# The passage into the second block: the order of sums, scalings, transposes and weight pieces between two stages of a two-block transformer kernel

### Which function is being tuned?

```
# end of first_block
y = (gelu(gate) * val) @ w_down            # 5632 -> 2048
x = x + rmsnorm(y, post_ffn_g)             # y * rsqrt(mean(y*y) + eps) * g
# beginning of second_block
h = rms_norm(x, g_mix)                     # x * rsqrt(mean(x*x) + eps) * g
proj = h @ w_in                            # q, k, v of 20 heads, then two gates
...
x = x + mixed @ w_out
x = x + square(relu(rms_norm(x, g_mlp) @ w_up)) @ w_down
```

### What was edited?

It has four parts. (1) On VectorE, `read_half` for half 1 comes before the additions of groups 2 and 3 of half 0; the mean of squares is a function of its own, `mean_square`, and comes three steps later; unit 2 is split before the low parts of group 2. ScalarE's order follows: unit 2, then `own(1)`, then `leading(0, 2)`. (2) GpSimd scales groups 0 and 1, ScalarE groups 2 and 3 (`scaled`), counted by a semaphore of its own. (3) The transposes of half 1 come before contraction blocks 13 and 15 of half 0 and 2 and 5 of half 1 of `in2`'s group 0; those of half 0 stay. (4) In `in2` a unit is split in two pieces of 1024 columns on ScalarE and VectorE, which wait for two landed parts or two counts of `hi_done`; SP's loads stay as they were.

```diff
-TURNS = (7, 9, 11, 13)
+TURNS = ((7, 9, 11, 13), ((0, 13), (0, 15), (1, 2), (1, 5)))
...
+        def in2_raw(at):
+
+            return raw8[:, at:at + 2, :].rearrange("p c (k n) -> p k c n", k=KPG)
...
-                pe.wait_ge(post_scaled, 4 * half + j + 1)
+                pe.wait_ge(post_scaled if j < 2 else post_scaled_act, 2 * half + j % 2 + 1)
...
-                        if half and kk in TURNS:
-                            turn_post(0, TURNS.index(kk))
+                        if half and kk in TURNS[0]:
+                            turn_post(0, TURNS[0].index(kk))
...
+                        if (half, kk) in TURNS[1]:
+                            turn_post(1, TURNS[1].index((half, kk)))
+
                         pe.wait_ge(h_ready, H_FROM["in2"] + KT * half + kk + 1)
-                        if not half and kk in TURNS:
-                            turn_post(1, TURNS.index(kk))
...
-                    for part in halves:
+                    for part in (0, 2):
                         j = st.piece(it, k, part) - st.pbase
-
-                        act.wait_ge(landed8[IN2_SLOT(j)], LANDED8[j])
-                        act.activation(dst[:, :, part, :], raw8[:, IN2_SLOT(j), :].rearrange("p (k n) -> p k n", k=KPG),
-                                       ACT.Copy).then_inc(hi_done, 1)
+                        at = IN2_SLOT(j)
+
+                        act.wait_ge(landed8[at], LANDED8[j])
+                        act.wait_ge(landed8[at + 1], LANDED8[j + 1])
+                        act.activation(dst[:, :, part:part + 2, :], in2_raw(at), ACT.Copy).then_inc(hi_done, 2)
...
+                def scaled(half):
+
+                    act.wait_ge(post_pow, half + 1)
+                    for j in range(2, 4):
+                        part = yT[:, half, 4 * j * P:4 * (j + 1) * P]
+                        act.activation(part, part, ACT.Copy, scale=rs[:, 2 + half:3 + half]).then_inc(post_scaled_act, 1)
...
                 own(0)
                 split(st, 0, 0)
+                scaled(0)
                 leading(0, 0)
                 split(st, 0, 1)
                 leading(0, 1)
+                split(st, 0, 2)
+                own(1)
                 leading(0, 2)
-                own(1)
-                split(st, 0, 2)
                 leading(0, 3)
                 split(st, 0, AHEAD)
+                scaled(1)
...
-                        dve.wait_ge(hi_done, st.piece(it, k, part) + 1)
-                        dve.tensor_tensor(l_w[:, :, part, :], raw8[:, IN2_SLOT(j), :].rearrange("p (k n) -> p k n", k=KPG),
-                                          h_w[:, :, part, :].bitcast(F32), ALU.subtract).then_inc(lo_done, 1)
+                        dve.wait_ge(hi_done, st.piece(it, k, part) + 2)
+                        dve.tensor_tensor(l_w[:, :, part:part + 2, :], in2_raw(IN2_SLOT(j)),
+                                          h_w[:, :, part:part + 2, :].bitcast(F32), ALU.subtract).then_inc(lo_done, 2)
...
                 read_half(0)
+                mean_square(0)
                 split(st, 0, 0)
                 add_post(0, 0)
                 add_post(0, 1)
                 lows(0, 0)
                 split(st, 0, 1)
                 lows(0, 1)
+                read_half(1)
                 add_post(0, 2)
+                split(st, 0, 2)
+                lows(0, 2)
+                mean_square(1)
                 add_post(0, 3)
-                lows(0, 2)
-                read_half(1)
-                split(st, 0, 2)
                 lows(0, 3)
                 split(st, 0, AHEAD)
...
-                    for j in range(4):
+                    for j in range(2):
                         part = yT[:, half, 4 * j * P:4 * (j + 1) * P]
                         pool.tensor_scalar(part, part, root, None, ALU.mult).then_inc(post_scaled, 1)
```

More of the change, by code:

```diff
@@ L487, in build @@
         mix_half, mix_turned = sem("mix_first_half"), sem("mix_turned")
-        post_sq, post_ms, post_pow, post_scaled, post_turned = (
-            sem(f"post_{n}") for n in ("squared", "ms", "pow", "scaled", "turned"))
+        post_sq, post_ms, post_pow, post_scaled, post_scaled_act, post_turned = (
+            sem(f"post_{n}") for n in ("squared", "ms", "pow", "scaled", "scaled_by_act", "turned"))
         x_half, sq6, fold6 = sem("x_half_added"), sem("x_half_squared"), sem("x_half_folded")
@@ L1912, in read_half, with mean_square @@
                     dve.tensor_tensor(dest, dest, token_banks(3)[half][:, :], ALU.add).then_inc(ev_done, 2)
+                def mean_square(half):
                     dve.wait_ge(post_sq, half + 1)
```

1 line of the change is left out of this document (removed).

### What does the profiler show before the change?

The page is one execution under the profiler, slowest core; times in us unless marked ns, Lnnn a source line. Parts: engine busy times, 40 slices in busy tenths (PEclk is TensorE's granted clock), DMA queues, the critical chain, the costliest instruction groups (busy, mean ns, idle before and its releaser), DMA issues.

```text
span 2521.0 us, 38233 instructions
## 1 busy us (share of the span) xinstructions
PE 2501.6 (99%) x13066; PEld 2134.5 (85%) x13066; DVE 1684.4 (67%) x2663; ACT 1226.2 (49%) x2144; POOL 276.3 (11%) x297
## 2 busy tenths in 40 slices
PE   9999999999999999999999999999999999999999
PEld 7888888888888888878888888888888888888888
DVE  7787889958885788576555554457575565665664
ACT  6656655434443444456566554445453443443442
POOL 0000215303330233040000000001100000000000
PEclk9999999999999999999999999999999999999999
DMA  7454545665555556646555456655465556555554
GB/s 245 159 169 162 168 134 191 194 211 183 188 193 194 186 187 192 206 125 205 183 179 177 155 175 194 196 187 198 153 216 192 192 184 200 187 197 189 187 194 134
DMA packets 197232, 463.75 MB, mean 184 GB/s; under 512 B 17482, under 2 KB 45166, under 8 KB 197102
## 3 DMA queue, kind: packets, MB, share of 16 engines
q1 hardware_dynamic: 196430, 459.91, 56.0%
q0 software_dynamic: 672, 2.11, 0.3%
HBM read 459.81 MB, written 2.14 MB: 183 GB/s over the span
## 4 chain that ended last, share of the span: by engine, by line
PE 83%; DVE 9%; issue 3%; ACT 3%; DMA 1%; DVEq 0%; SPq 0%; POOL 0%; ACTq 0%; POOLq 0%
PE G L845 46%; PE SB L845 34%; DVE wlo L1874 3%; PE MB L845 2%; DVE wlo L1863 1%; ACT y L1619 1%; ACT whi L1504 1%; DVE y L2130 1%; DMA raw<-in_in 1%; PE SB L1424 0%; DVE hS L1932 0%; DVE x L1924 0%; DMA x<-in_xT 0%; PE SB L1345 0%; DVE og L2213 0%
## 5 line engine op out<-in xcount | busy, mean ns | idle before, releaser
L1874 DVE TENSOR_TENSOR wlo<-raw,whi 128x1024 fp32r<-128x1024 f32 x446 | 546.3, 1265 | 81.6 <-ACT whi L1504 70.8
L845 PE MATMUL SB<-whi,hS 128*128 128x512 f32 x1728 | 546.8, 393 | 0.0
L845 PE MATMUL G<-hS,whi 128*128 128x512 f32 (+1 forms) x2240 | 534.5, 391 | 2.4 <-DVE hS L2331 1.2
L1871 DVE TENSOR_TENSOR wlo<-raw,whi 128x1024 fp32r<-128x1024 f32 (+1 forms) x304 | 352.1, 1199 | 262.1 <-ACT whi L1501 261.1
L1504 ACT ACTIVATE whi<-raw 128x1024 fp32r<-128x1024 f32 x446 | 449.0, 1051 | 127.9 <-PE SB L845 63.3
L845 PEld LDWEIGHTS G<-hS,whi 128*128 128x128 f32 x2240 | 409.6, 188 | 86.9 <-issue 3.4
L1501 ACT ACTIVATE whi<-raw 128x1024 fp32r<-128x1024 f32 (+1 forms) x304 | 298.7, 1029 | 352.7 <-PE SB L845 289.2
L845 PEld LDWEIGHTS SB<-whi,hS 128*128 128x128 f32 x1728 | 325.4, 188 | 67.2
L845 PE MATMUL SB<-wlo,hS 128*128 128x512 f32 x864 | 337.1, 390 | 0.0
L1605 ACT ACTIVATE tmp<-G 128x256 f32<-128x256 f32 x231 | 87.8, 380 | 503.9 <-PE G L845 503.9
L845 PE MATMUL G<-aS,whi 128*128 128x512 f32 x1248 | 300.3, 391 | 0.0
(11 more groups left out here) (237 smaller groups left out, 2281.4 us busy)
## 6 DMA issues: line engine op xcount, KB each, us to landing
raw<-in_up SPq DMA_DIRECT2D x304, 512.0 KB, 4.5
raw<-in_dn SPq DMA_DIRECT2D x216, 512.0 KB, 4.4
raw<-in_in SPq DMA_DIRECT2D x192, 256.0 KB, 3.6
raw<-in_in SPq DMA_DIRECT2D x64, 512.0 KB, 4.7
raw<-in_out SPq DMA_DIRECT2D x64, 512.0 KB, 4.4
raw<-in_mix SPq DMA_DIRECT2D x64, 512.0 KB, 4.0
raw<-in_mix SPq DMA_DIRECT2D x32, 384.0 KB, 3.7
raw<-in_in SPq DMA_DIRECT2D x32, 192.0 KB, 3.0
```

Source lines behind the costliest of these rows:

```text
L845: return pe.matmul(o, w, m, start=start, stop=stop, skip_group_check=half_first)
L1871: dve.tensor_tensor(group_weights(wlo, slot, half, depth(st, k)), group_raw(h0 % RAW_SLOTS, depth(st, k)), group_weights(whi, slot, half, ...
L1874: dve.tensor_tensor(wlo[:, slot, a * P:b * P], raw[:, h0 % RAW_SLOTS, 0:(b - a) * P], whi[:, slot, a * P:b * P].bitcast(F32), ALU.subtract ...
```

### How long did it take before?

| what | us |
|---|---|
| median of 3 runs (lowest, highest) | 2525.06 (2523.07, 2525.88) |
| the profiled execution, its own time | 2522.77 |
| its span | 2521.0 |
| TensorE, a matmul in flight | 2501.6 (99% of the span) |
| VectorE busy | 1684.4 (67%) |
| ScalarE busy | 1226.2 (49%) |
| GpSimd busy | 276.3 (11%) |

### Faster or slower?

About level: a run takes 0.20% more time than it did.

The changed kernel takes **2528.77 us** (median of 20 runs, 2526.71 to 2531.06). The kernel before, run beside it, takes 2523.43 us (20 runs, 2522.41 to 2525.88). The ratio is 1.0020, with a 95% interval of 1.0014 to 1.0026: 5.3 us slower. That is small, but the interval leaves 1 out, and the fastest run of the changed kernel is slower than the slowest of the other. The forecast was 2527.5 us, in a range from 2521.0 to 2532.5.

A forecast was written before the change was run, and what follows sets the result against it. TensorE is busy 2501.6 of 2521.0 us; in the passage, what counts is when VectorE is through. Terms +2.1 + 2.2 - 0.8 = +3.5 us, added to 2524.0, gave 2527.5 us, range 2521 to 2532.5.

The forecast's parts named there:

- Transposes later: Half 1's transposes behind block 12: TensorE waits 3.8 us there, VectorE waits for transposes; +2.1 us at half clock, else +0.6.
- Wider pieces, first units: Units 0 and 1 of in2: VectorE starts 0.42 us later, ending half 0's group 1 low parts at about 1093.2, not 1092.75.
- Scaling shared: ScalarE's scalings fill its holes at no cost; nobody waits for GpSimd's; one GpSimd scaling costs VectorE 0.4 us.
- Unit 4 ready 4.1 us after ScalarE begins it: Unit 4 beside GpSimd's folding: two turns instead of four, so ready after 4.1 us, not 5.5.
- Folding 15 to 16 us: GpSimd's folding of x squared after the squares, waiting on wider VectorE pieces: 15 to 16 us instead of 13.3.
- What gives some back: First head's transposes lose their 0.82 us wait, -0.8 us; half clock after unit 4 falls into the folding wait, costing nothing.
- The +2.2: TensorE waits before the 128x1 sums for GpSimd's folding, slowed by wider pieces: +2.2 us, other end -1.4.
- First head's transposes: TensorE's 0.82 us wait for VectorE there disappears because TensorE comes later relative to that chain: -0.8 us.
- The other 50 units: Later in2 units, 1151 to 1450 us: each ready 0.4 us later but hidden behind busy TensorE; taken as 0.
- paid twice: Rival: a second half-clock stretch after the wait for the folded sums; +6.9 us, 2531; chance 0.19.
- GpSimd not held up: Rival: wide pieces do not delay GpSimd's folding, TensorE resumes earlier at unit 4; -1.6 to -0.1, 2522.5 to 2524; chance 0.17.
- As built: Rival: VectorE has unit 3 ready by 1100.5, both TensorE waits and the half clock go; -9, 2515.5; chance 0.04.

The follow-up runs named there:

- e3: Changed kernel with half 1's transposes back before contraction blocks 7, 9, 11, 13 of half 0; 2527.17 us, ratio 1.0017.
- e6: Changed kernel with units 0 to 3 of in2 in four pieces of 512, later units in two of 1024; 2526.98 us, ratio 1.0015.
- e1: Changed kernel with all of in2's units again in four pieces of 512 on ScalarE and VectorE; 2524.57 us, ratio 1.0007.
- e2: Kernel before with only the pieces of 1024 in in2 added; 2528.03 us, ratio 1.0021.
- e7: Changed kernel with units 0 to 7 of in2 in four pieces of 512, the other 52 in two of 1024; 2527.51 us, ratio 1.0013.
- e12: Changed kernel with pieces of 512 on ScalarE and of 1024 on VectorE; 2529.84 us, ratio 1.0025.
- e13: Kernel before with only ScalarE's squares moved into its idle time; 2519.78 us, ratio 0.9984.
- e4: Changed kernel with GpSimd's folding in six steps, not ten, and 16 products of 128x1 on TensorE, not 4; 2528.09 us, ratio 1.0019.
- e10: Changed kernel with pieces of 512, squares spread over ScalarE's idle time, half 1's transposes before blocks 12, 14, 0, 3; 2519.53 us, ratio 0.9990.
- e5: Kernel before with GpSimd's folding in six steps, not ten, and 16 products of 128x1 on TensorE, not 4; 2527.69 us, ratio 1.0016.

### Why the prediction held, point by point

- **The size and the sign** were right: +3.5 us forecast, +4.4 in the profiled execution without the shift of the first block, +5.3 in the medians.
- **Transposes later** (+2.1 forecast): the squares start 1.9 us later. The mechanism is right, since e3, with the transposes back, starts them 1.6 us earlier. The make-up of the sum is half wrong, and that the errors cancel is luck. VectorE's wait of 1.50 us before half 1's first addition lies within the 1 to 2 forecast (1.03 at full clock). But the half clock that I took for the other 1.5 us didn't come in this execution (granted clock 1.00), and TensorE waited 3.06 us at block 12 and not 3.8. TensorE had itself come later to that block, by its wait in half 0. What came in the place of the half clock: unit 3 was ready 20.9 us after half 0's first transposes, where the working has 20.0, and VectorE's wait was 0.5 longer than the 1.03. Behind the later unit 3 are the wide units 0 to 3. They cost 1.5 us, as e6 shows by making them narrow.
- **Which terms were mis-sized there**: *Wider pieces, first units*, put at 0.4 us, and the sentence in *Scaling shared* that nobody waits for GpSimd's scaling any more. I had priced what a scaling takes from VectorE, and not what wide pieces take from the scaling: two last 1.6 us longer, with TensorE waiting 1.36 and VectorE 1.06 for it. The 0.4 us do not show where they were forecast: half 0's first addition starts 1.87 us after the transposes in the changed kernel and 1.88 in e1. e2 has the same two waits without sharing. What the half clock would have cost, e7 shows against e1, to which it is equal up to there: 1.8 us.
- **Unit 4 ready 4.1 us after ScalarE begins it**: 4.03. **Folding 15 to 16 us**: 16.17. TensorE was to be 3.6 us later at the sums than counted from unit 4 (1.4 + 2.2): 9.19 - 5.58 = 3.6. And the sums stand 13.28 us after ScalarE begins unit 4, where the working has 13.3. The wait itself shows as only 0.96 us, since the half clock after unit 4 eats into it, as *What gives some back* had it.
- **Which one is the cost?** The +2.2 came out as a time, but it isn't what narrow pieces would give back. e1's second column shows the snag: with narrow pieces that half clock alone costs 1.8 us, and the folding adds 1.8 (e6 less e1). Against it stands the earlier unit 4, -1.4. So of these 2.2 us e1 wins 0.4 (12.88 us for 13.28).
- **First head's transposes**, -0.8: -0.9 (14.20 for 15.09), and the wait is gone.
- **The other 50 units**, 0: this is wrong by **1.2 us** (359.43 for 358.20). The working had the delay, 0.4 us a unit, and called it hidden. I looked at whether TensorE would lack a unit, and not at who stands behind the unit in VectorE's order: there the delay reaches TensorE at four places.
- **The chances**: "paid twice" did not happen in the changed kernel, but did in e2 and e3 (sums at half clock, 16.8 to 17.0 us to the head for 14.2), so its 0.19 was not idle. Here the half clock after unit 4 had eaten the wait for the sums down to 0.96 us. In e12, where 1.86 us were left of it, the clock fell a second time (15.82 us to the head). "GpSimd not held up" is ruled out by 16.17 us. "As built" is ruled out by the wait of 3.06 us. VectorE had unit 3 ready 20.92 us after the first transposes, before 20.36: with wide pieces the order gained nothing. With narrow ones it did (19.42 in e1), and the later transposes took that back.
- **Two slips in the working** change nothing: 1099.6 + 1.2 + 1.05 is 1101.85 and not 1101.95, and 3.4 + 2.7 + 3.4 us in the last case make 9.5, thus 2514.5.

The Trainium skill (SBUF — State Buffer, SBUF: two separate sides) has the pair of ports taken exclusively by whichever operation starts first, and for its whole length. For two operations with two SBUF inputs the trace agrees: folding step and residue strictly alternate, and a residue's length sets the step's wait (13.2 us for pieces of 512, 16.2 for 1024). The same section limits it to VectorE operations that have two SBUF inputs or a two-port mode. e13 agrees there too: beside the folding the low parts, with two SBUF inputs, take three times their time, and the additions, which read one input from an accumulator bank, take 1.11 us as ever. For GpSimd's scaling beside pieces of 512 the trace differs from the rule, as said in the prediction: a scaling costs VectorE 0.4 us and not its whole length.

### What carries over to other kernels?

Before making pieces wider to save fixed cost, look at three things: which engine takes turns with the piece (here GpSimd), what small work stands behind the unit, and how close the second engine follows the first, since it can only begin after the first wide piece. Work that only needs an early input (here squares) belongs into the idle time ahead of the critical handoff and not directly before it; one such move gave 4.0 us here, where the reordering on three engines gave nothing that shows. And a wait near the length at which the clock has fallen before may or may not be followed by a fall: price it from both sides.

### What did the runs show of the hardware?

- **The same wait, with and without a fall of the clock.** Waits of 3.06 to 3.17 us at block 12 were followed by clock 1.00 in the changed kernel, e1 and e6 and by 0.50 in e4, e7 and e10. The wait of 3.39 us at block 7 was followed by a fall in the kernel before and in e13, and by none in e5, which is the kernel before up to there (TensorE's row and the window of the earlier trace rows, clock 1.00):

```profile
1100.35 0.63 PE L906 MATMUL G<-cs,y 128*128 128x128 f32 x4 [3.39 <-issue]
...
1099.50:1106.40 6.90, 4.32 (x25) 3.45 (x25) 6.43 (x15) 3.80 (x11) 6.90 (x4) 1.00 0.80 262
```

  So the length of the wait doesn't decide it in this range. The Trainium skill (TensorE: Matmul & The Clock Gate, What's actually happening) calls the watching free-running, and these runs agree. Waits of 3.6 us and more at unit 4 or at block 12 all had a fall behind them (e12's 3.60 the shortest), which cost 1.4 to 1.9 us at unit 4; those of 1.2 to 2.73 us at unit 4 had none. But a wait of 1.86 us before the sums, in e12, had one.
- **A fall that costs nothing.** e5 ran the stretch after block 7 at full clock and the kernel before at half, yet the squares start 31.17 and 31.12 us after half 0's first transposes. TensorE had time to lose there, as the prediction read it from the chain of waits.
- **Turns, and their step size.** A folding step of 512 and a residue of 512 cost each other about 1.7 us a pair; the small steps of 256 and 128 let VectorE through in 1.22 and 0.94. Taking small steps away made VectorE slower (e5).
- **GpSimd can be starved by VectorE's back-to-back pieces**: two scalings 3.64 us with narrow pieces, 4.1 and 4.2 with one engine wide, 5.24 with both. Why one engine alone gives half of it was not tried.
- **What stays open**: how often the clock falls at block 12 in the changed kernel. The record has each run's mean granted clock. It was 0.999 in seven of the 20 runs (mean time 2527.9 us), 0.998 in ten (2528.8) and 0.997 in three (2530.8, the slowest three). The profiled execution, at 0.999, has one fall, of 6.9 us, so other runs spend more time at half clock, and it shows in their time. But a mean doesn't say at which wait.
